# Merge products split in two and moved within the GDN and RWKV stages of a hybrid decoder layer, with first products between the token transposes

### Which function is being tuned?

```python
def hybrid_mixer(h, w_in, gdn_p, mla_p, rwkv_p, w_branch, w_out, cos, sin):
    proj = h @ w_in
    gq, gk, gv, gz, gb, ga, cq, ckv, kpe, rw, gate_logits = _split(proj, IN_SPLITS)
    y_a = gated_deltanet(gq, gk, gv, gz, gb, ga, *gdn_p)
    y_b = mla(cq, ckv, kpe, *mla_p, cos, sin)
    y_c = rwkv7_time_mix(rw, *rwkv_p)
    gate = jax.nn.sigmoid(gate_logits.astype(F32)).reshape(B, T, N_BRANCH, D_MODEL)
    merged = (gate[:, :, 0] * (y_a @ w_branch[0]) + gate[:, :, 1] * (y_b @ w_branch[1])
              + gate[:, :, 2] * (y_c @ w_branch[2]))
    return merged.astype(h.dtype) @ w_out

# x = x + hybrid_mixer(rmsnorm(x)); x = x + hierarchical_moe(rmsnorm(x)); out = rmsnorm(x)
```

### What was edited?

- Start: the products of the first two weight blocks are made one token slice at a time between the transposes, six slices behind. The small block's split gets buffers of its own, so that the third block's split is made inside the loop as well. The loads of the constants and the meta tokens move to SyncE's queue.
- MLA: the key is rotated first, with its own banks for the rotations, and the first z block stands in two halves between the rotations. The first RWKV block takes the place of the last z block.
- GDN: two more RWKV blocks are placed ahead of the chunk loop. In each chunk 3 of a block's 16 products come before the wait for the right-hand side, and 13 at the end of the chunk.
- GDN norm: merge blocks 0 and 1 stand before and between the transposes of the normed output. ScalarE's LoRA functions come before the last RWKV blocks.
- RWKV: two merge blocks, gate and branch apart, stand between the score products, and the exponentials come one block earlier. In each chunk the gate products stay where the whole block was, the output products that need no solution come before the wait for it, and the branch products come last. VectorE's state update no longer waits for the output products.
- Experts: TensorE reads the number of rounds in each fourth expert of the loop in place of after the loop.

The diff, cut to its core (the matching edits on ScalarE's, GpSimd's and SyncE's sides and the renumbering are mostly left out):

```diff
@@ -384,11 +389,23 @@
-        RKV_EARLY, RKV_PREP = 2, 7
+        RKV_EARLY, RKV_PREP = 2, 9
         RKV_CHAIN = RKV_EARLY + 4 + RKV_PREP
...
+
+        def rkv_part(pe, j, k0, k1):
+
+            n, m = N_RKV + j, M_RKV + j
+            if k0 == 0:
+                weights(pe, n)
+                pe.wait_ge(pev, m - 1)
+            w = ring[:, n % 4, :].rearrange("p (k n) -> p k n", k=KT)
+            for k in range(k0, k1):
+                mm = pe.matmul(psum[m % 2][:, 0:T], w[:, k, :], HT[:, k, :], start=k == 0, stop=k == KT - 1)
+            if k1 == KT:
+                mm.then_inc(pdone, 1)
...
@@ -402,7 +419,7 @@
             mm.then_inc(b_t, 1)
-            for j in range(RKV_EARLY):
+            for j in range(1, RKV_EARLY):
                 rkv_block(pe, j)
...
@@ -467,6 +484,7 @@
                     mm.then_inc(k_ks, 1)
+                rkv_part(pe, RKV_CHAIN + c, 0, 3)
                 pe.wait_ge(k_r, c + 1)
...
@@ -492,17 +510,21 @@
                     mm.then_inc(k_t, 1)
-                rkv_block(pe, RKV_CHAIN + c)
+                rkv_part(pe, RKV_CHAIN + c, 3, KT)
             for j in range(RKV_CHAIN + NC, 24):
...
+            merge_block(pe, 0)
             pe.wait_ge(k_n, 3)
             for g in range(4):
+                if g == 2:
+                    merge_gate(pe, 1)
                 if g >= 2:
...
                 mm.then_inc(k_y, 1)
+            merge_branch(pe, 1)
...
@@ -583,8 +605,15 @@
             act.activation(stats[:, 40:56], stats[:, 24:40], ACT.Sqrt, scale=1.0 / 128, bias=con_("eps")).then_inc(k_nr, 1)
+            act.wait_ge(s_lr, 1)
+            act.activation(LR[0:64, 0, PAD:TP], LR[0:64, 0, PAD:TP], ACT.Tanh)
+            act.activation(LR[:, 1, PAD:TP], LR[:, 1, PAD:TP], ACT.Sigmoid)
+            act.activation(LR[0:32, 2, PAD:TP], LR[0:32, 2, PAD:TP], ACT.Sigmoid)
+            act.drain().then_inc(r_lr, 1)
             for j in range(RKV_CHAIN + NC, 24):
                 rkv_evac(act, j)
+            for u in range(2):
+                merge_evac(act, u)
...
@@ -780,7 +809,7 @@
-        U_SUMS, U_BONUS, U_EXPS, U_PREP, U_STORE, U_CHAIN = 3, 5, 7, 10, 17, 20
+        U_SUMS, U_BONUS, U_EXPS, U_PREP, U_STORE, U_CHAIN = 3, 5, 6, 8, 18, 20
         TWICE_FROM = 8
...
@@ -866,7 +895,7 @@
                 m += 1
-            for u in range(U_SUMS):
+            for u in range(2, U_SUMS):
                 merge_block(pe, u)
...
@@ -894,7 +923,9 @@
                 mm.then_inc(r_a, 1)
-            for u in range(U_PREP, U_CHAIN):
+                if c % 2 and c < 8:
+                    (merge_branch if c % 4 == 3 else merge_gate)(pe, U_PREP + c // 4)
+            for u in range(U_PREP + 2, U_CHAIN):
                 merge_block(pe, u)
...
@@ -930,15 +961,31 @@
                     tokens(c + 1)
-                merge_block(pe, FILL[c])
+                merge_gate(pe, FILL[c])
                 pe.wait_ge(r_sr, c + 1)
...
                 mm.then_inc(r_sa, 1)
-                if FILL2[c] is not None:
-                    merge_block(pe, FILL2[c])
+
+                def out_products(rows, rhs_of):
+
+                    for h in HEADS:
+                        q, o = place_of(h), psum[2 + h % 2][quad(h), 64 * (h // 8):64 * (h // 8) + 64]
+                        mm = pe.matmul(o, AM4[quad(h), c, q, rows], rhs_of(h, q), start=False, stop=rows.start == 0,
+                                       tile_position=(32 * (h // 2 % 4), 32 * (h // 2 % 4)), skip_group_check=True)
+                    return mm
+
+                if c:
+                    if c > 1:
+                        pe.wait_ge(r_yo, c - 1)
+                    pe.wait_ge(r_tk, min(c + 2, NC))
+                    for h in range(RH):
+                        o = psum[2 + h % 2][quad(h), 64 * (h // 8):64 * (h // 8) + 64]
+                        pe.matmul(o, XR[half(h), 0, h // 2, t], RS[half(h), h // 2, :], start=h < 8, stop=False,
+                                  tile_position=(64 * (h % 2), 32 * (h // 2 % 4)), skip_group_check=True)
+                    out_products(slice(64, 96), lambda h, q: VV[quad(h), c % 2, q, :])
                 pe.wait_ge(r_ss, c + 1)
...
@@ -950,19 +997,10 @@
                 if c:
-                    if c > 1:
-                        pe.wait_ge(r_yo, c - 1)
-                    pe.wait_ge(r_tk, min(c + 2, NC))
-                    for h in range(RH):
-                        o = psum[2 + h % 2][quad(h), 64 * (h // 8):64 * (h // 8) + 64]
-                        pe.matmul(o, XR[half(h), 0, h // 2, t], RS[half(h), h // 2, :], start=h < 8, stop=False,
-                                  tile_position=(64 * (h % 2), 32 * (h // 2 % 4)), skip_group_check=True)
-                    for rows, rhs_of in ((slice(64, 96), lambda h, q: VV[quad(h), c % 2, q, :]), (slice(0, 32), lambda h, q: SK[quad(h), q, :])):
-                        for h in HEADS:
-                            q, o = place_of(h), psum[2 + h % 2][quad(h), 64 * (h // 8):64 * (h // 8) + 64]
-                            mm = pe.matmul(o, AM4[quad(h), c, q, rows], rhs_of(h, q), start=False, stop=rows.start == 0,
-                                           tile_position=(32 * (h // 2 % 4), 32 * (h // 2 % 4)), skip_group_check=True)
-                    mm.then_inc(r_yp, 1)
+                    out_products(slice(0, 32), lambda h, q: SK[quad(h), q, :]).then_inc(r_yp, 1)
+                merge_branch(pe, FILL[c])
+                if FILL2[c] is not None:
+                    merge_block(pe, FILL2[c])
             if U_END < 32:
...
@@ -1044,19 +1082,33 @@
+        def merge_loads_at(u):
+
+            return N_MERGE + 3 * (u // 2) if u >= 2 else N_FIRST
+
+        def merge_products(u):
+
+            return M_MERGE + 2 * u if u >= 2 else M_FIRST + 2 * u
+
+        def merge_gate(pe, u):
+
+            n = merge_loads_at(u) + 2 * (u % 2)
+            weights1(pe, n)
+            wg = ring[:, n % 4, :].rearrange("p (k n) -> p k n", k=KT)
+            dense(pe, merge_products(u), [(128, SEQ, wg[:, k, :], HT[:, k, META:T], k == 0, k == KT - 1) for k in range(KT)])
+
+        def merge_branch(pe, u):
+
+            n, j = merge_loads_at(u) + 1, u % 2
+            weights1(pe, n)
+            wb = ring[:, n % 4, :].rearrange("p (k n) -> p k n", k=8)
+            dense(pe, merge_products(u) + 1, [(128, SEQ, wb[:, k, 128 * j:128 * (j + 1)], Y[:, BRANCHES[u // 16], k, :], k == 0, k == 7)
+                                              for k in range(8)])
+
...
-            turn, blk = divmod(u, 16)
-            b = BRANCHES[turn]
-            pair, j = divmod(blk, 2)
-            n = N_MERGE + 24 * turn + 3 * pair
-            m = M_MERGE + 2 * u
-            weights1(pe, n + 2 * j)
-            wg = ring[:, (n + 2 * j) % 4, :].rearrange("p (k n) -> p k n", k=KT)
-            dense(pe, m, [(128, SEQ, wg[:, k, :], HT[:, k, META:T], k == 0, k == KT - 1) for k in range(KT)])
-            weights1(pe, n + 1)
-            wb = ring[:, (n + 1) % 4, :].rearrange("p (k n) -> p k n", k=8)
-            dense(pe, m + 1, [(128, SEQ, wb[:, k, 128 * j:128 * (j + 1)], Y[:, b, k, :], k == 0, k == 7) for k in range(8)])
+            merge_gate(pe, u)
+            merge_branch(pe, u)
...
@@ -1193,18 +1250,19 @@
                     keep(c + 1)
-                merge_evac(act, FILL[c])
+                gate_evac(act, FILL[c])
                 act.wait_ge(r_sa, c + 1)
...
                 act.activation(SK.rearrange("p a b -> p (a b)"), psum[6][:, 256:512], ACT.Copy).then_inc(r_ss, 1)
-                if FILL2[c] is not None:
-                    merge_evac(act, FILL2[c])
                 if c:
...
                     mm.then_inc(r_yo, 1)
+                branch_evac(act, FILL[c])
+                if FILL2[c] is not None:
+                    merge_evac(act, FILL2[c])
             for z in range(2):
...
@@ -1289,6 +1347,7 @@
             v.tensor_tensor(T1, T1, T3, ALU.mult)
+            v.wait_ge(mg_done, 2)
             for i in range(8):
...
@@ -1321,8 +1380,6 @@
                 v.wait_ge(r_up, c + 1)
-                if c:
-                    v.wait_ge(r_yp, c)
                 for j in range(4):
...
@@ -1620,6 +1677,8 @@
                             c = 3 * j + h
+                            if j == 3 and h:
+                                n_rounds = rounds(pe)
                             pe.wait_ge(eld[(c + 1) % 4], (r * (NE // 4) + i) * 80 + expert_loads(c))
...
@@ -1656,9 +1715,9 @@
-
-            one_round(0)
-            n_rounds = rounds(pe)
+                return n_rounds
+
+            n_rounds = one_round(0)
             with pe.If(n_rounds > 1), pe.Fori(1, n_rounds) as r:
...
@@ -1965,25 +2026,41 @@
-        def first_blocks(pe):
-
-            pe.wait_ge(s_ws, 2)
-            w = [[WP[n][h][:, 0:KT * width].rearrange("p (k n) -> p k n", k=KT) for h in range(2)] for n, width in ((0, 16), (1, 128))]
-            for k in range(KT):
-                pe.wait_ge(s_hts, k + 1)
-                for n, width in ((0, 16), (1, 128)):
```

(147 more changed lines are left out.)

25 lines of the change are left out of this document (7 added, 18 removed).

### Where does the old version spend its time?

How to read it: one execution, slowest core, us unless ns; L and a number is a source line. 1 busy time by engine, 2 the same in 40 slices (tenths; PEclk the granted TensorE clock), 3 DMA queues, 4 the chain that set the end, 5 groups by cost and what they waited for, 6 DMA issues and landing times.

```text
span 2432.6 us, 40940 instructions
## 1 busy us (share of the span) xinstructions
PE 1992.7 (82%) x17382; PEld 1437.5 (59%) x17382; DVE 873.3 (36%) x1373; ACT 429.0 (18%) x863; POOL 162.0 (7%) x170
## 2 busy tenths in 40 slices
PE   7999999998999989888899998666666666666665
PEld 5999866767776878776799994222222222222222
DVE  5565552175235439200354344222222222222222
ACT  2100012330212210111234342111111111111101
POOL 0000000001000010211146310000000000000000
PEclk9999999999997989998999999888888888888887
DMA  5555442235323445432366578999999999999997
GB/s 165 152 156 172 130 138 70 74 100 141 88 72 94 132 122 155 127 88 71 105 191 204 201 258 341 420 422 422 422 422 422 422 422 422 422 422 422 422 422 291
DMA packets 355874, 592.65 MB, mean 244 GB/s; under 512 B 16992, under 2 KB 302176, under 8 KB 305552
## 3 DMA queue, kind: packets, MB, share of 16 engines
q1 hardware_dynamic: 332688, 565.97, 62.7%
q10 hardware_dynamic: 21792, 21.48, 2.6%
q0 software_dynamic: 1280, 3.54, 0.7%
HBM read 587.10 MB, written 3.87 MB: 243 GB/s over the span
## 4 chain that ended last, share of the span: by engine, by line
PE 51%; DMA 33%; DVE 7%; DVEq 3%; issue 2%; SPq 1%; ACT 1%; POOL 1%; POOLq 0%; ACTq 0%
PE bank L1942 26%; DMA arena<-in_e_up 19%; DMA arena<-in_e_down 12%; PE bank L1964 9%; PE bank L1628 4%; PE bank L1022 4%; DVE arena L602 1%; SPq L1547 1%; DVE arena L599 1%; DVEq L600 1%; PE bank L1654 1%; DVEq L647 1%; DVE arena L596 1%; DMA arena<-in_w_in 1%; DVEq L603 1%
## 5 line engine op out<-in xcount | busy, mean ns | idle before, releaser
L1942 PE MATMUL bank<-arena 128*128 128x256 f32 (+3 forms) x2944 | 694.1, 397 | 1.5 <-issue 1.5
L1942 PEld LDWEIGHTS bank<-arena 128*128 128x128 f32 (+2 forms) x2944 | 565.7, 195 | 123.6 <-issue 26.8
L1628 PE MATMUL bank<-arena 128*32 128x256 f32 x4096 | 321.9, 483 | 222.5 <-DMA arena<-in_e_up 222.5
L1628 PEld LDWEIGHTS bank<-arena 128*32 128x32 f32 x4096 | 164.0, 138 | 402.3 <-issue 226.4
L1840 DVE TENSOR_TENSOR arena<-arena,bank 128x512 f32<-128x512 f32 x264 | 169.7, 684 | 578.7 <-PE bank L1605 566.0
L2083 ACT ACTIVATE arena<-bank 128x256 f32<-128x256 f32 (+5 forms) x211 | 81.7, 388 | 905.1 <-PE bank L1942 657.4
L1654 PE MATMUL bank<-arena 128*32 128x512 f32 x1024 | 128.7, 623 | 68.6 <-DMA arena<-in_e_down 55.1
L1964 PE MATMUL bank<-tokens_upper,weights_upper 128*128 128x272 f32 (+2 forms) x592 | 172.9, 292 | 3.8 <-DVEq L2197 3.4
L1964 PE MATMUL bank<-tokens_lower,weights_upper 128*128 128x272 f32 (+2 forms) x592 | 172.2, 291 | 0.0
L1964 PE MATMUL bank<-tokens_upper,weights_lower 128*128 128x272 f32 (+2 forms) x592 | 172.0, 290 | 0.0
L1942 PE MATMUL bank<-parts_at 128*128 128x256 f32 x1152 | 137.7, 283 | 4.3 <-issue 4.3
(11 more groups left out here) (367 smaller groups left out, 1659.0 us busy)
## 6 DMA issues: line engine op xcount, KB each, us to landing
arena<-in_e_gate SPq DMA_DIRECT2D x64, 2048.0 KB, 29.4
arena<-in_e_up SPq DMA_DIRECT2D x64, 2048.0 KB, 32.8
arena<-in_e_down SPq DMA_DIRECT2D x64, 2048.0 KB, 31.0
arena<-in_w_in SPq DMA_DIRECT2D x116, 1024.0 KB, 5.2
arena<-in_w_branch SPq DMA_DIRECT2D x24, 1024.0 KB, 5.3
arena<-in_w_out ACTq DMA_DIRECT2D x16, 1024.0 KB, 7.6
arena<-in_w_q_up SPq DMA_DIRECT2D x8, 576.0 KB, 3.9
arena<-in_w_kv_up SPq DMA_DIRECT2D x4, 1024.0 KB, 4.9
```

What stands on the lines that cost most here:

```text
L1628: mm = pe.matmul(psum[2][32 * q:32 * q + 32, 0:256], XGT[:, b, jj, 32 * m:32 * m + 32], w[:, :, k, 128 * q:128 * q + 128], start=h == 0 an ...
L1942: mm = pe.matmul(psum[m % 2][0:rows, 0:cols], lhs, rhs, start=first, stop=last)
```

### How fast was the old version?

| | |
|---|---|
| time, median of 3 | 2435.55 us |
| profiled execution: its own time | 2434.46 us |
| profiled execution: span | 2432.6 us |
| mean granted TensorE clock | 0.917 |
| TensorE busy | 1992.7 us (82%) |
| VectorE busy | 873.3 us (36%) |
| ScalarE busy | 429.0 us (18%) |
| GpSimd busy | 162.0 us (7%) |
| DMA | 592.65 MB, mean 244 GB/s |

### What happened to the run time?

The edit saved 2.8% of the run time.

The kernel after takes 2365.81 us, the median of 4 runs (2363.71 to 2368.44), against 2435.19 us before (4 runs): 0.9716 of it, 95% interval 0.9699 to 0.9733, or 69.4 us less. It is faster, as forecast, but by far more than the 41 us forecast and outside the range of 2378 to 2415 us. The profiled execution took 2364.59 us, with a span of 2362.8 us.

What follows compares the result with a forecast made beforehand. TensorE was taken to set the pace ahead of the experts, the weights' stream from there. Gains of 42.6 + 7 less 6 and 2, about 41 us, gave 2395 us, with 2378 to 2415 us expected 8 times in 10.

Steps and rivals of the forecast that it cites:

- TensorE sets the pace ahead of the experts: Ahead of the experts TensorE is busy nearly everywhere; time saved there should reach the end in full through the weights' stream.
- The filled waits: Merge products or projection-block parts moved into TensorE's stalls: RWKV state 14.9 us, scores 8.5, GDN chunks 6.6, inverse 6.1, split weights 3.4.
- the round count: Expert loop: reading it inside, where TensorE waits for weights anyway, takes away most of 3.07 us at the end.
- the other small stalls: Rotation stalls, waits for the kept solution and the start: some 7 us more, against some 6 us of stalls not filled wholly.
- One new wait ahead of the RWKV score products: Two merge blocks leave there while the exponentials move up by one, so about 1 to 3 us are waited.
- The change removes hardly any work: Whole kernel: the change moves merge products or parts of a projection block into TensorE's stalls, removing hardly any work.
- The strongest way to the other side: Ahead of the experts a falling clock stretches 1400 us of matmuls by 3%, 42 us, giving about 2440 us; slower: chance 0.02.

### Why the direction of the prediction was right and its size wrong

The main cause of the measured 69.4 us: TensorE paces everything ahead of the experts, and filling its stalls, mostly with full-size products (128 x 256 or 128 x 272), took away 41.9 us of idle time and also made the same 17382 matmuls 27.9 us faster, since the granted clock fell to 1.2 GHz less often. The forecast of 2395 us counted the first only; the kernel took 2365.81 us.

- *TensorE sets the pace ahead of the experts, and the weights' stream carries a gain to the end.* Right. The expert stage took 955.7 us before and 955.0 us after, at 411 GB/s both times; what was won before it arrived whole.
- *The filled waits: 14.9 us for the RWKV state, 8.5 us between the RWKV score products, 6.6 us in the GDN chunks, 6.1 us for the GDN inverse, 3.4 us for split weights.* Right, all but 1.5 us of these 39.5 us went. With the other small waits, and less the new ones, the idle time fell by 41.9 us; 41 us were forecast. That the two are so close is luck in part: new waits took 11.8 us where 2 were counted, the round count gave 1 us of 3, and the other small stalls gave some 15 us, where 7 less 6 us had been counted. With the GDN chunk's products put back behind their wait alone, the kernel took 7.4 us more, where 6.6 us of waits had been read and 8.3 us came back.
- *The round count read inside the expert loop in place of after it, 3 us.* Wrong in size: the stretch without a visible cause ahead of the last sums went from 3.07 to 2.07 us. Most of it was not the read.
- *One new wait ahead of the RWKV score products, 1 to 3 us.* It was 0.9 us. Two others were missed: 6.7 us for the inverse of the RWKV matrices (from the end of the score products to the first product of the chunk loop it is 111.3 us, 109.5 us before, while the ten blocks that stand between got shorter, 106.4 to 103.7 us), and 4.2 us for the log decays of GDN, where an RWKV block no longer stands. They are inside the 41.9 us.
- *"The change removes hardly any work", so a matmul costs what it cost.* This is the step that failed. It priced a stall at its own length and put the faster matmuls behind it at nothing; they measured 27.9 us. In the RWKV chunk loop before, the clock was 0.91 and a merge block behind 6 to 10 us of small products and stalls took 10.5 to 12.7 us; after, in most chunks it takes 10.8 us in two parts, and the clock is 0.96. The loop gained 26.4 us, of which 11.2 us were busy time.
- *The strongest way to the other side, a denser stream that lowers the clock, as it was at 0.85 to 0.93 in parts of the RWKV chunks already.* It went the other way: 0.917 to 0.929 over the span. The low clock of those chunks had been seen, and was read as a sign of too much work in place of too little.

What shows that the thin stretches with their stalls held the clock down, and not something else in the change: with useless full-size products put into the waits for the RWKV state in the kernel before, and nothing moved, the clock of the loop rose from 0.91 to 0.98 and its useful products took 157.7 us in place of 174.2 us; the loop was 15.7 us shorter while it did more work. (As a whole that kernel took 5.9 us less: its expert stage became 14.7 us longer in the profiled execution, with 153 packets of instruction loads in place of 89.) The new loop alone in the kernel before gave 28.9 us, with 17.4 us less idle time in the loop; the old loop in the kernel after cost 32.3 us, with 19.8 us more.

What in a stretch counts, the idle time or the lack of full-size products, these runs part only roughly. With the output products moved ahead alone, 7.0 us of idle time left the loop without a full-size product in their place; the clock rose from 0.91 to 0.92 and 3.3 us of busy time were gained. With the merge blocks split as well it rose to 0.95, and 10.3 us were gained.

In the other stages (16.7 us of the busy time) the cause is read from the traces: the clock was higher there, and the gain in the two stages that hardly wait (projections, ten merge blocks, 2.7 us each) lies behind stalls that were filled. The ten blocks took 103.9 us in each of the three kernels that fill the stalls ahead of them, and 105.1 to 106.8 us in the five that do not. It was not tested apart.

The Trainium skill, in "TensorE: Matmul & The Clock Gate", section Part 1, has the same direction: "the default state is throttled, and activity releases the throttle." The RWKV chunk loop with useless products in its stalls agrees with it (0.91 to 0.98).

### What carries over to other kernels?

Where TensorE is the limit, price a stall by the granted clock behind it as well as by its length: compare the same full-size block right behind the stall (12.7 us for a merge block of the RWKV loop) and at the full clock (10.5 us). Spreading full-size filler work so that some of it stands in each stretch of small products was worth more here than the waits say: the new RWKV loop alone gave 28.9 us for 17.4 us of idle time, with each filler split in two to serve two stretches. Stalls of 0.8 us in stretches of 4.3 us, in the GDN loop, cost their own length only. After a change in the number of instructions ahead of a large loop, look at the packets of the instruction queue: 153 in place of 89 went with 14.7 us here.

### What did the runs show of the hardware?

- Useless work can pay: 15.95 us of it in the stalls of the RWKV chunk loop shortened that loop by 15.7 us, and the kernel by 5.9 us.
- With 128 more TensorE instructions ahead of the expert loop the queue of instruction loads moved 64 more packets of 16 KB (153 in place of 89), and the 8 passes of that loop took 14.7 us longer. With 256 more it moved 90, and the stage took 955.75 us against 955.68 us. The Trainium skill, "Runtime: NRT & Kernel Launch", section "Instruction fetch mechanics", has refills in blocks of 16 KiB, which are 256 instructions. By the same section a taken branch to a block that is not held loads it before execution goes on. The packets agree: one more for 256 more instructions, and many more for a loop that comes to lie otherwise.
- TensorE can also stay at 1.2 GHz while it is busy without a break. Behind the LoRA products (64 rows each, clock 0.58), it was busy 21.3 us of 21.3 us with full-size merge products at 0.50 before (40 records, where 10.53 us at full clock hold 48), and the kernel after has the like (0.65 over 30 us). By the sentence of the Trainium skill quoted above activity releases the throttle; for these 21.3 us it did not, and the measurement decides. Columns as in the stage windows, kernel before:

```profile
729.50:743.70 14.20, 13.29 (x33) 6.95 (x33) 13.13 (x18) 7.21 (x15) 0.00 (x0) 0.58 0.03 8
743.70:765.00 21.30, 21.30 (x40) 10.36 (x40) 14.97 (x18) 3.56 (x9) 0.00 (x0) 0.50 0.24 70
```
